# Matmul groups interleaved over PSUM tiles in a four-layer trunk kernel

**Trace summary.** How to read it: one execution, slowest core, us unless ns; L and a number is a source line. 1 busy time by engine, 2 the same in 40 slices (tenths; PEclk the granted TensorE clock), 3 DMA queues, 4 the chain that set the end, 5 groups by cost and what they waited for, 6 DMA issues and landing times.

```text
span 9295.0 us, 122538 instructions; the slowest of 8 cores (9225.1 to 9295.0 us)
## 1 busy us (share of the span) xinstructions
PE 5358.6 (58%) x32960; PEld 3503.1 (38%) x32960; DVE 3449.8 (37%) x6779; ACT 2450.1 (26%) x5895; POOL 1526.3 (16%) x1408
## 2 busy tenths in 40 slices
PE   2777744677555555788556444454333467777434
PEld 2335633333443344534445222222111353366334
DVE  1322133322665666321111455566555113311333
ACT  0441022331332233233222222222222334411221
POOL 1000001000000000300000345455444111000110
PEclk5777877787555555889878766666665688888776
DMA  9331111244222222244222222222121214311101
GB/s 171 53 50 47 43 46 41 61 102 106 80 80 78 75 80 79 54 101 97 57 54 64 67 79 79 64 65 72 63 78 67 93 51 62 60 43 51 41 30 55
DMA packets 925470, 636.46 MB, mean 68 GB/s; under 512 B 321536, under 2 KB 884864, under 8 KB 912512
## 3 DMA queue, kind: packets, MB, share of 16 engines
q1 hardware_dynamic: 545856, 397.04, 14.2%
q0 software_dynamic: 181184, 107.76, 8.7%
q10 hardware_dynamic: 197760, 123.81, 4.3%
HBM read 512.25 MB, written 217.58 MB: 79 GB/s over the span
## 4 chain that ended last, share of the span: by engine, by line
PE 45%; DVE 19%; ACT 11%; issue 10%; DMA 9%; POOL 3%; DVEq 1%; ACTq 1%; SPq 0%; POOLq 0%
PE ps L183 45%; DVE t L183 7%; DVE arena L183 6%; ACT arena L183 5%; DVE big L183 4%; DMA bigb<-XBC_d 3%; ACT big L183 3%; POOL arena L183 2%; DVE stat L183 2%; DMA arena<-ada_w 1%; ACT t L183 1%; POOL big L183 1%; ACT L183 1%; DVEq L180 1%; DMA arena<-V_d 1%
## 5 line engine op out<-in xcount | busy, mean ns | idle before, releaser
L183 PE MATMUL ps<-arena 128*128 128x512 bf16 (+4 forms) x11712 | 2192.7, 337 | 1203.6 <-DVE arena L183 422.1
L183 PEld LDWEIGHTS ps<-arena 128*128 128x128 bf16 (+1 forms) x11712 | 1076.9, 105 | 2556.0 <-issue 1933.8
L183 PE MATMUL ps<-bigb,arena 128*128 128x256 bf16 x8928 | 1108.9, 289 | 747.7 <-DVE bigb L183 437.1
L183 PEld LDWEIGHTS ps<-bigb,arena 128*128 128x128 bf16 x8928 | 911.3, 103 | 937.6 <-issue 777.6
L183 PE MATMUL ps<-big,cst_sb 128*128 128x256 f32 x1728 | 562.5, 497 | 600.7 <-ACT big L183 582.8
L183 PEld LDWEIGHTS ps<-big,cst_sb 128*128 128x128 f32 x1728 | 437.9, 260 | 717.3 <-issue 630.8
L183 PE MATMUL ps<-arena,cst_sb 128*128 128x512 f32 x768 | 572.8, 851 | 137.2 <-POOL arena L183 132.5
L183 POOL TENSOR_TENSOR X<-X,t 128x256 f32<-128x256 f32 x384 | 278.1, 724 | 2183.7 <-DVE t L183 2155.6
L183 ACT ACTIVATE t<-ps,PV 128x256 f32<-128x256 f32 x576 | 261.3, 472 | 1108.4 <-PE ps L183 1108.3
L183 POOL TENSOR_TENSOR arena<-t,cst_sb 128x512 f32<-128x512 f32 x384 | 461.0, 1214 | 538.3 <-PE ps L183 325.8
L183 DVE TENSOR_TENSOR arena<-arena 128x512 bf16<-128x512 f32 x384 | 448.1, 1186 | 142.6 <-ACT arena L183 134.9
(11 more groups left out here) (86 smaller groups left out, 5873.0 us busy)
## 6 DMA issues: line engine op xcount, KB each, us to landing
big<-btab SPq DMA_DIRECT2D x192, 320.0 KB, 3.5
arena<-ada_w POOLq DMA_DIRECT2D x24, 1024.0 KB, 11.7
arena<-conv_w_in POOLq DMA_DIRECT2D x96, 256.0 KB, 6.3
C_d<-t ACTq DMA_DIRECT2D x192, 128.0 KB, 1.8
big<-C_d SPq DMA_DIRECT2D x24, 1024.0 KB, 6.1
bigb<-XT_d SPq DMA_DIRECT2D x48, 512.0 KB, 3.5
YF_d<-big SPq DMA_DIRECT2D x24, 1024.0 KB, 5.2
big<-YF_d SPq DMA_DIRECT2D x24, 1024.0 KB, 4.8
```

The costliest lines, as they stand in the source:

```text
L183: ins = getattr(eng, fn[0])(*fn[1], **fn[2])
```

**Old kernel.**

- median time (two runs): 9276.24 us (9258.45 to 9294.03)
- profiled execution: its own time, span of the slowest core: 9296.55 us, 9295.0 us
- spans of the 8 cores: 9225.1 to 9295.0 us
- PE busy, instructions: 5358.6 us (58%), 32960
- PEld busy, instructions: 3503.1 us (38%), 32960
- DVE, ACT, POOL busy: 3449.8 us, 2450.1 us, 1526.3 us
- mean granted TensorE clock of that core: 0.725 of full speed
- chain that ended last, by engine: PE 45%, DVE 19%, ACT 11%, issue 10%, DMA 9%

**Reference program.**

```python
def conformer_conv_mixer(h, w_in, b_in, w_dw, b_dw, ln_w, ln_b, w_out, b_out):
    v, g, z = jnp.split(h @ w_in + b_in, 3, axis=-1)
    u = v * jax.nn.sigmoid(g)
    u = depthwise_conv(u, w_dw, b_dw)          # 31 taps, centred
    u = jax.nn.silu(layer_norm(u, ln_w, ln_b))
    return (u * jax.nn.silu(z)) @ w_out + b_out

def na_latent_mixer(h, k_ctx, v_ctx, w_in, rpb, w_out):
    B, T, _ = h.shape
    q, k, v, z = na_project(h, w_in)           # h @ w_in, split in four, 16 heads of 64
    o = neighbourhood_attention(q, k, v, k_ctx, v_ctx, rpb)
    return (o.reshape(B, T, NA_WIDTH) * jax.nn.silu(z)) @ w_out

# ssd_mixer, its input projection
    z, xbc, dt_raw = jnp.split(h @ w_in, [SSD_INNER, 2 * SSD_INNER + 2 * SSD_GN], axis=-1)
```

**Modification.** In four places the loops are turned: the two or three token tiles of 512 (in the depthwise stage four tiles of 256) get a PSUM bank each, and for every `k` the matmuls of all tiles with the same stationary operand follow one another. Every matmul call is still made. In the depthwise stage four tiles now share one `bigb` buffer, with a stride of 288 columns. In attention the value products of both heads are interleaved by tile (same `vT`), then come both denominators, then the normalisation of both heads. The choice of engine for evictions goes by `(mm + tp) % 2` instead of `mm % 2`.

```diff
--- before.py
+++ after.py
@@ -486,14 +486,16 @@
                 bv = PV[:, m, r_bin:r_bin + 1]
                 bg = PV[:, m, r_bin + 1:r_bin + 2]
                 bz = PV[:, m, r_bin + 2:r_bin + 3]
-                for tp in range(NHALF // 2):
-                    hl = slice(tp * 512, (tp + 1) * 512)
-                    hbs = [Hb[2 * tp], Hb[2 * tp + 1]]
-                    pss = [K.ps() for _ in range(3)]
-                    for q in range(3):
-                        for k in range(NCH):
-                            P.op('pe', 'matmul', pss[q][0][:], lhsT=wt[:, k, q * 128:(q + 1) * 128], rhs=H[:, k, hl],
-                                 start=(k == 0), stop=(k == NCH - 1), r=[wb] + hbs, w=[pss[q][1]], inc=(k == NCH - 1))
+                for tpg in ([0, 1], [2]):
+                  pssg = {tp: [K.ps() for _ in range(3)] for tp in tpg}
+                  for q in range(3):
+                      for k in range(NCH):
+                          for tp in tpg:
+                              P.op('pe', 'matmul', pssg[tp][q][0][:], lhsT=wt[:, k, q * 128:(q + 1) * 128],
+                                   rhs=H[:, k, tp * 512:(tp + 1) * 512], start=(k == 0), stop=(k == NCH - 1),
+                                   r=[wb, Hb[2 * tp], Hb[2 * tp + 1]], w=[pssg[tp][q][1]], inc=(k == NCH - 1))
+                  for tp in tpg:
+                    pss = pssg[tp]
                     for sub in range(2):
                         tt = half * NHALF + 2 * tp + sub
                         sl = slice(tt * TT, (tt + 1) * TT)
@@ -520,29 +522,34 @@
                         out=dgv[:, k * 128:(k + 1) * 128], in0=ident, scalar1=PV[:, m, r_wdw + k:r_wdw + k + 1],
                         scalar2=None, op0=ALU.mult, r=[cst_b, PV_b], w=[dg_b])
                 bdw = PV[:, m, VROW['conv_b_dw%d' % j]:VROW['conv_b_dw%d' % j] + 1]
-                for (s0, L) in SEQS:
-                    for t0 in range(s0, s0 + L, TT):
-                        n = min(TT, s0 + L - t0)
+                tiles = [(s0, L, t0) for (s0, L) in SEQS for t0 in range(s0, s0 + L, TT)]
+                for gi in range(0, len(tiles), 4):
+                    grp = tiles[gi:gi + 4]
+                    uu, uu_b = bigb.next()
+                    uv = uu[:].rearrange("p c t -> p (c t)")
+                    n = TT
+                    W_ = n + 32
+                    for jj, (s0, L, t0) in enumerate(grp):
                         lo = max(t0 - 15, s0)
                         hi = min(t0 + n + 15, s0 + L)
-                        uu, uu_b = bigb.next()
-                        uv = uu[:].rearrange("p c t -> p (c t)")
                         if lo > t0 - 15 or hi < t0 + n + 15:
-                            P.op('dve', 'memset', uv[:, 0:n + 30], 0.0, w=[uu_b])
-                        P.dma('sp', 'dma_start', 
-                            out=uv[:, lo - (t0 - 15):hi - (t0 - 15)], in_=U_d[m * 128:(m + 1) * 128, lo:hi],
-                            r=[U_b], w=[uu_b])
-                        pt, pb = K.ps()
-                        for k in range(31):
-                            P.op('pe', 'matmul', 
-                                pt[:, 0:n], lhsT=dgv[:, k * 128:(k + 1) * 128], rhs=uv[:, k:k + n],
-                                start=(k == 0), stop=(k == 30), r=[dg_b, uu_b], w=[pb], inc=(k == 30))
+                            P.op('dve', 'memset', uv[:, jj * W_:jj * W_ + n + 30], 0.0, w=[uu_b])
+                    for jj, (s0, L, t0) in enumerate(grp):
+                        lo = max(t0 - 15, s0)
+                        hi = min(t0 + n + 15, s0 + L)
+                        P.dma('sp', 'dma_start', out=uv[:, jj * W_ + lo - (t0 - 15):jj * W_ + hi - (t0 - 15)],
+                              in_=U_d[m * 128:(m + 1) * 128, lo:hi], r=[U_b], w=[uu_b])
+                    pts = [K.ps() for _ in grp]
+                    for k in range(31):
+                        for jj in range(len(grp)):
+                            P.op('pe', 'matmul', pts[jj][0][:, 0:n], lhsT=dgv[:, k * 128:(k + 1) * 128],
+                                 rhs=uv[:, jj * W_ + k:jj * W_ + k + n], start=(k == 0), stop=(k == 30),
+                                 r=[dg_b, uu_b], w=[pts[jj][1]], inc=(k == 30))
+                    for jj, (s0, L, t0) in enumerate(grp):
                         ct, ct_b = t512.next()
-                        P.op('act', 'activation', out=ct[:, 0:n], in_=pt[:, 0:n],
-                                                                              func=AF.Identity, bias=bdw, scale=1.0,
-                             r=[pb, PV_b], w=[ct_b])
-                        P.dma('auto', 'dma_start', 
-                            out=C_d[m * 128:(m + 1) * 128, t0:t0 + n], in_=ct[:, 0:n], r=[ct_b], w=[C_b])
+                        P.op('act', 'activation', out=ct[:, 0:n], in_=pts[jj][0][:, 0:n], func=AF.Identity, bias=bdw, scale=1.0,
+                             r=[pts[jj][1], PV_b], w=[ct_b])
+                        P.dma('auto', 'dma_start', out=C_d[m * 128:(m + 1) * 128, t0:t0 + n], in_=ct[:, 0:n], r=[ct_b], w=[C_b])
             wo_t = wmem.rearrange("p (k n) -> p k n", k=NCH)
             for hh in range(2):
                 P.dma('pool', 'dma_start', 
@@ -634,15 +641,16 @@
                 for sec, dstd, dst_b in ((0, Q_d, Q_b), (1, K_d, K_b), (3, SZ_d, SZ_b)):
                     for hb in range(2):
                         wt, wb = load_w(na_w_in, [(sec * D + hb * 512, 512)])
-                        for tp in range(NHALF // 2):
-                            hl = slice(tp * 512, (tp + 1) * 512)
-                            hbs = [Hb[2 * tp], Hb[2 * tp + 1]]
-                            for mm in range(4):
-                                pt, pb = K.ps()
-                                for k in range(NCH):
-                                    P.op('pe', 'matmul', pt[:], lhsT=wt[:, k, mm * 128:(mm + 1) * 128], rhs=H[:, k, hl],
-                                         start=(k == 0), stop=(k == NCH - 1), r=[wb] + hbs, w=[pb], inc=(k == NCH - 1))
-                                ch = hb * 4 + mm
+                        for mm in range(4):
+                            ptl = [K.ps() for _ in range(NHALF // 2)]
+                            for k in range(NCH):
+                                for tp in range(NHALF // 2):
+                                    P.op('pe', 'matmul', ptl[tp][0][:], lhsT=wt[:, k, mm * 128:(mm + 1) * 128],
+                                         rhs=H[:, k, tp * 512:(tp + 1) * 512], start=(k == 0), stop=(k == NCH - 1),
+                                         r=[wb, Hb[2 * tp], Hb[2 * tp + 1]], w=[ptl[tp][1]], inc=(k == NCH - 1))
+                            ch = hb * 4 + mm
+                            for tp in range(NHALF // 2):
+                                pt, pb = ptl[tp]
                                 for sub in range(2):
                                     tt = half * NHALF + 2 * tp + sub
                                     sl = slice(tt * TT, (tt + 1) * TT)
@@ -650,7 +658,7 @@
                                     ot, ot_b = b512.next()
                                     if sec == 3:
                                         P.op('act', 'activation', out=ot[:], in_=pt[:, cs], func=AF.Silu, r=[pb], w=[ot_b])
-                                    elif mm % 2 == 0:
+                                    elif (mm + tp) % 2 == 0:
                                         P.op('act', 'activation', out=ot[:], in_=pt[:, cs], func=AF.Copy, r=[pb], w=[ot_b])
                                     else:
                                         P.op('dve', 'tensor_copy', out=ot[:], in_=pt[:, cs], r=[pb], w=[ot_b])
@@ -727,20 +735,23 @@
                             else:
                                 P.op('act', 'activation', out=pT[:, 0:N], in_=ps_[:, 0:N], func=AF.Exp, scale=0.125,
                                      r=[ps_b], w=[pT_b])
+                    accs = [(K.psacc(), K.psacc()) for _ in range(2)]
+                    nt_ = len(alltiles)
+                    for ti, tile in enumerate(alltiles):
+                        for hh in range(2):
+                            pT, pT_b = pts[(hh, ti)]
+                            (po, po_b), _ = accs[hh]
+                            P.op('pe', 'matmul', po[:, 0:N], lhsT=vT[:, tile, :], rhs=pT[:, 0:N], start=(ti == 0), stop=(ti == nt_ - 1),
+                                 r=[vT_b, pT_b], w=[po_b], inc=(ti == nt_ - 1))
+                    for hh in range(2):
+                        _, (pd, pd_b) = accs[hh]
+                        for ti, tile in enumerate(alltiles):
+                            pT, pT_b = pts[(hh, ti)]
+                            P.op('pe', 'matmul', pd[:, 0:N], lhsT=onesb[:], rhs=pT[:, 0:N], start=(ti == 0), stop=(ti == nt_ - 1),
+                                 r=[onesb_b, pT_b], w=[pd_b], inc=(ti == nt_ - 1))
                     for hh in range(2):
                         R = slice(hh * 64, hh * 64 + 64)
-                        po, po_b = K.psacc()
```

(33 more changed lines are left out.)

**Effect.** Run time went up by 2.4%.

The kernel after takes 9477.3 us (median of 11 runs, 9416.7 to 9536.11), beside 9264.56 us for the kernel before on the same chip. The ratio is 1.0243, with a 95% interval of 1.0202 to 1.0285: slower by 2.4%. The forecast was 9445 us, 9340 to 9540.

The account below looks back on a forecast made before the run. TensorE was taken as not held by weight loads, with VectorE carrying latent attention's chain, so only start times move. 9276 + 96 + 30 + 46 + 14 gave about 9460 us, lowered for unseen slack to 9445 us, range 9340 to 9540.

Parts of the forecast that it names:

- No gain from reuse: Projection and other matmuls: as many weight loads as before (32,960 for 32,960 matmuls), still hidden beneath the matmuls, so no gain.
- 128 latent blocks x 0.75 = 96 us, context blocks 30 us: Attention: first denominator seven matmuls later, 0.75 us per latent block; 64 context blocks wait for earlier buffers, estimated 0.5 us each.
- Three more clears and three more transfers at each of 16 channel blocks, 46 us: Depthwise stage: the first group needs four clears and four transfers, lengthening TensorE's 15.21 us stop by 2.9 us per block.
- The attention projection waits for all six tiles, 14 us: Attention projections: the first group needs all six normalised tiles before it can run, about 14 us.
- Taking off for slack: Whole kernel: the sum of about 9460 us was lowered a little, to 9445 us, for slack not visible.
- within 2%: Whole kernel: time within 2% of before, chance 0.54, against 0.42 for slower by over 2%.
- The other side, about 9010 us by a shorter matmul period: TensorE-bound parts: alternating PSUM banks or repeated weights cut the period by 5% of 5359 us; faster by over 2%: 0.04.

**Why the prediction was right, and where its sum ran short.**

The main cause: in attention the two heads' value products were moved ahead of both softmax denominators. VectorE carries the chain of a block. It now has 21 matmuls instead of 14 ahead of its first reciprocal in a latent block and waits 2.52 us instead of 1.77, and the attention stage grew from 1454 to 1582 us, 128 of the 196 us that the traces differ by. With the old order put back alone the stage took 1453.9 us and the kernel 1.0082 times the time before, instead of 1.0243.

- **"No gain from reuse."** Right. Matmuls and loads number 32,960 each before and after, and the 512-column matmuls have a period of 0.217 and 0.218 us with a load of 0.098 us under each. With only the projections changed the kernel took 1.005 times the time before (1.0006 to 1.0094). Whether fewer loads would have helped wasn't tried; in the projections the trace names no wait for a load.
- **"128 latent blocks x 0.75 = 96 us, context blocks 30 us."** Right in mechanism and size: 126 us forecast, 128.3 measured. Latent blocks came 0.77 us later each (9.40 against 8.63), context blocks 0.52 (4.19 against 3.67; the 0.5 of the forecast was an estimate without a row behind it, but the wait that it named is the one in the trace: the second head's product stands still until VectorE has read the previous block's bank). That the position counts and not the interleaving is shown by two runs: with the products no longer interleaved but the denominators still behind them the stage took 1575.0 us, and with the interleaving kept but the first denominator ahead of it 1379.6 us.
- **"Three more clears and three more transfers at each of 16 channel blocks, 46 us."** Right, a little small: the stop of 15.1 us between blocks became 18.2, and the two depthwise stages grew by 21.5 and 21.6 us in the mean of six cores. On the cores whose matmuls kept their usual period throughout they grew by 23.7 and 24.4 us, and the projections ahead of them by 2.2 and 2.8 us, since the first group of each stage starts later too: 53 us together. With a first group of one tile the depthwise stages fell back to 459.6 and 460.1 us and those projections to 442.9 and 437.9 us, though all other groups still shared their diagonals.
- **"The attention projection waits for all six tiles, 14 us."** Right: two stops of 7.4 us, 14.7 us in the stage in the mean of six cores, 18.1 on undisturbed ones; the last 3 us have no cause shown.
- **Taking off for slack.** This is the weak step. The terms gave 186 us, about 9460 us; the forecast went down to 9445 for slack that had no name, and gave "within 2%" the larger chance (0.54 against 0.42), where the ratio came out at 1.0243 with an interval wholly above 1.02. No slack showed: the four stages in question lost 186.1 us in the mean of six cores, the whole trace 195.6. On undisturbed cores attention lost 128 us (126 forecast), the depthwise part 53 (46) and the attention projection 18 (14), and the state-space projection lost 5.5, for which the sum had nothing: 205 us, more than the sum and not less. The measured medians differ by 213 us, with an interval of 187 to 264, so these 205 account for it within its noise. The forecast's rise of 169 us is 44 short of the measured 213; its start from 9276 us, 12 above the kernel before of the same chip, gave 12 of these back.
- **The other side, about 9010 us by a shorter matmul period,** did not come: no stage got faster by more than 2.9 us, and the period of the projection matmuls was 0.217 us before and 0.218 after.

**What to carry to other kernels.**

Count the weight loads before reordering for reuse: if the profile has one load for each matmul even where the stationary operand already repeats, and the matmul's period is that of its columns, expect turning the loops to do no more than move the times at which results are ready, as it did here. When matmul groups are put in a new order, ask for each group which other engine waits for it and place that one first; here seven matmuls of 0.107 us moved ahead of such a group cost 0.77 us in each of 128 latent blocks, and with the context blocks 128 us, while the order with that group first won 75. A larger first group must also wait for all of its inputs: keep the first group after a stop small and batch behind it.

**What the runs showed of the hardware.**

In the attention stage the granted clock stayed between its two levels in the mean (0.57 of full speed before, 0.56 after, 0.58 with the first denominator moved ahead), though the stage's length changed by 203 us; the 128-column matmuls there followed at about 0.105 us, 1.47 us for 14, which is the 1.2 GHz level. In some stretches, in every trace and with either order of the loops, a few cores ran 512-column matmuls at 0.263 us instead of 0.216 us, at a lower mean granted clock (0.76 beside 0.89), which made one stage up to 78 us longer on one core. Four matmul groups taking turns over four PSUM banks ran as fast as one group alone: within the channel blocks the two depthwise stages took 343 to 352 us after and 343 to 361 us before, per core, without the stops, and 343 to 347 us in both on the cores without such stretches.
